# Moving one weight load behind the gathers, and one row read behind the last scatter, in a decoder layer with 32 experts

### Which function is being tuned?

```python
x = x + concat([pool_out, att_out]) @ w_out
h2 = rmsnorm(x, norm2_g)
logits = h2 @ router_w + router_b
top_v, top_i = top_k(logits, 4)            # 4 of 32 experts
gates = softmax(top_v)
for e in 32 experts:                       # on the rows of h2 routed to e
    gate, up = split(h2 @ w_gate_up[e] + b_gate_up[e])     # 1024 -> 2048
    gate, up = min(gate, 7), clip(up, -7, 7)
    y = ((up + 1) * gate * sigmoid(1.702 * gate)) @ w_down[e] + b_down[e]
x = x + sum over the 4 ranks of gates * y
out = rmsnorm(x, final_g)
```

### Which lines change?

SyncE issues the load of units 0 and 1 of expert 1 behind the landing of the three gathers, not ahead of it. TensorE gets two warm-up products ahead of the job table and two fewer at the kernel's start. At the end, rank 2 is read for tiles 0 to 2 in the early read, and only tile 3's rank 2 is late; it waits for the last scatter to land and stands between rank 3 of tiles 0 and 1 and that of tiles 2 and 3. Before, rank 2 of tiles 2 and 3 was read as soon as GpSimd had issued the last scatter.

```diff
@@ sync
             sp.dma_start(h2_rows.rearrange("(t p r) q -> t p (r q)", t=TT, p=P)[TT - 1], hbuf[:, (TT - 1) % 2, :])\
                 .then_inc(h2_last, 16)
+            for c in range(NCH):
+                sp.wait_ge(gathered_first[c], 16)
             sp.wait_ge(two_full[0], 16)
             load_two(1, 0, 1)
-            for c in range(NCH):
-                sp.wait_ge(gathered_first[c], 16)
             sp.wait_ge(ssq_done, 2 * TT)
...
-            read_rank(TOPK - 2, slice(0, TT // 2))
+            read_rank(TOPK - 2, slice(0, TT - 1))
             total = counted(njobs)
             sp.wait_ge(dn_done, total + AHEAD)
             sp.sem_inc(waited_sp, 1)
-            sp.wait_ge(handed, 1)
-            late = slice(TT // 2, TT)
-            sp.dma_start(rank_space(TOPK - 2)[:, late, :], by_rank[TOPK - 2][:, late, :]).then_inc(ranks_late, 16)
             sp.wait_ge(scattered, njobs * 32 + 32)
             for t in range(TT):
+                if t == TT // 2:
+                    sp.dma_start(rank_space(TOPK - 2)[:, TT - 1, :], by_rank[TOPK - 2][:, TT - 1, :]).then_inc(ranks_late, 16)
                 sp.dma_start(final_rank(t), by_rank[TOPK - 1][:, t, :]).then_inc(last_in[t], 16)
@@ tensor
-            for _ in range(7):
+            for _ in range(5):
                 pe.matmul(bank[7][:, 0:256], warm[:, 0:P], warm[:, 0:256], start=True, stop=True)
...
             first_chunks = pe.value_load(njobs_i[0:1, 7:8], min_val=LEAST, max_val=NCH)
+            keep_warm(2)
             job_table()
...
-                pe.wait_ge(ranks_late if k == TOPK - 2 else ranks_in[k], 16)
+                pe.wait_ge(ranks_in[k], 16)
                 for t in tail:
+                    if k == TOPK - 2 and t == TT - 1:
+                        pe.wait_ge(ranks_late, 16)
                     tail_part(t, tail_diag(t, k), ranked(k, t), False, False)
@@ gpsimd
-            pool.sem_inc(handed, 1)
```

More of the change, by code:

```diff
@@ L380, in program @@
         last_in = [sem(f"last_in{t}") for t in range(TT)]
-        handed, ranks_late = sem("handed"), sem("ranks_late")
+        ranks_late = sem("ranks_late")
         sum_done, fin_done, out_done = sem("sum_done"), sem("fin_done"), sem("out_done")
```

### Where does the old version spend its time?

One profiled execution on the slowest core, in us unless ns is written; L12 is line 12 of the kernel. 1 busy time (PEld: TensorE's weight loads), 2 busy tenths in 40 slices (PEclk: granted clock), 3 DMA queues, 4 the chain that ended last, 5 costly groups with the idle time before them and its releaser, 6 DMA issues.

```text
span 1270.6 us, 25170 instructions
## 1 busy us (share of the span) xinstructions
PE 1204.5 (95%) x8990; PEld 449.8 (35%) x8991; DVE 529.0 (42%) x1657; ACT 178.8 (14%) x333; POOL 227.8 (18%) x233
## 2 busy tenths in 40 slices
PE   9999999989999999999999998889999799988987
PEld 7744555433333323333333322223333232222222
DVE  3013232464444544444444433334444343433446
ACT  2014332211111011111110100001111011010002
POOL 0065333011111111111111111111111111110110
PEclk9999999999999999999999998999999899998999
DMA  9622210269999999999999999999999999999998
GB/s 363 271 100 87 96 59 26 116 252 382 425 422 422 424 424 424 427 424 425 426 424 426 425 425 425 425 424 425 425 425 426 424 426 424 426 425 426 424 421 310
DMA packets 46557, 456.64 MB, mean 359 GB/s; under 512 B 8170, under 2 KB 9542, under 8 KB 20798
## 3 DMA queue, kind: packets, MB, share of 16 engines
q1 hardware_dynamic: 35756, 433.24, 81.6%
q0 software_dynamic: 9424, 21.77, 4.5%
q10 hardware_dynamic: 1346, 1.21, 0.3%
HBM read 445.71 MB, written 16.81 MB: 364 GB/s over the span
## 4 chain that ended last, share of the span: by engine, by line
PE 63%; DMA 31%; DVE 3%; POOL 2%; issue 1%; SPq 1%; ACT 0%; DVEq 0%; POOLq 0%
PE bank L940 32%; DMA arena<-in_w_gate_up 23%; PE bank L968 11%; PE bank L618 6%; PE bank L700 4%; DMA arena<-in_w_down 4%; PE bank L959 3%; PE bank L644 2%; PE bank L687 1%; DMA xs<-in_x 1%; PE bank L659 1%; PE bank L673 1%; PE bank L908 1%; DVE arena L1684 1%; DMA y_rows<-hT,arena 1%
## 5 line engine op out<-in xcount | busy, mean ns | idle before, releaser
L940 PE MATMUL bank<-arena,hT 128*32 128x512 f32 x5064 | 577.1, 609 | 44.9 <-DMA arena<-in_w_gate_up 42.7
L940 PEld LDWEIGHTS bank<-arena,hT 128*32 128x32 f32 x5064 | 159.1, 112 | 431.1 <-issue 370.6
L968 PE MATMUL bank<-arena,hT 128*64 128x512 f32 x1024 | 226.8, 595 | 5.6 <-DVE hT L1696 5.6
L1292 POOL DMA_INDIRECT hT<-h_rows,arena x81 | 82.4, 1018 | 289.1 <-issue 166.2
L1194 ACT ACT_TABLE_LOAD x48 | 61.6, 1283 | 502.0 <-DVE hT L1674 501.7
L1684 DVE TENSOR_TENSOR arena<-bank,gain 128x512 f32<-128x512 f32 x80 | 55.3, 691 | 180.4 <-PE bank L940 180.4
L968 PEld LDWEIGHTS bank<-arena,hT 128*64 128x64 f32 x1024 | 70.7, 137 | 153.4 <-issue 129.6
L1327 POOL DMA_INDIRECT y_rows<-hT,arena x32 | 32.7, 1022 | 443.5 <-DVE hT L1710 223.6
L618 PE MATMUL bank<-hT,arena 128*128 128x512 f32 x224 | 101.6, 601 | 0.0
L1194 ACT ACTIVATE arena<-arena 128x256 f32<-128x256 f32 x80 | 33.3, 417 | 353.2 <-DVE arena L1686 353.2
L1714 DVE TENSOR_TENSOR hT<-bank,gain 128x512 f32<-128x512 f32 x32 | 22.1, 692 | 110.8 <-PE bank L968 110.8
(11 more groups left out here) (201 smaller groups left out, 819.1 us busy)
## 6 DMA issues: line engine op xcount, KB each, us to landing
arena<-in_w_gate_up SPq DMA_DIRECT2D x128, 2048.0 KB, 23.4
arena<-in_w_down SPq DMA_DIRECT2D x64, 2048.0 KB, 19.1
arena<-in_w_in SPq DMA_DIRECT2D x9, 1024.0 KB, 17.6
arena<-in_w_out SPq DMA_DIRECT2D x4, 1024.0 KB, 14.7
arena<-y_rows SPq DMA_DIRECT2D x2, 2048.0 KB, 28.6
arena<-bias_by_dist POOLq DMA_DIRECT2D x6, 512.0 KB, 3.9
arena<-in_x_t SPq DMA_DIRECT2D x4, 512.0 KB, 13.1
xs<-in_x SPq DMA_DIRECT2D x4, 512.0 KB, 13.8
```

Source lines behind the costliest of these rows:

```text
L940: mm = pe.matmul(bank[c][j * CH:(j + 1) * CH, :].rearrange("p (g n) -> p g n", g=2), xT[:, c, k * CH:(k + 1) * CH], w[:, :, j * Q:(j + 1) ...
L968: mm = pe.matmul(bank[3][g * 2 * CH:(g + 1) * 2 * CH, :], aT_pair[:, k].rearrange("p c s -> p (c s)"), w[:, g * 2 * Q:(g + 1) * 2 * Q], st ...
L1292: pool.indirect_dma_start(xg[:, c, :], None, h2_rows, bass.IndirectOffsetOnAxis(ap=idx_g[:, c:c + 1], axis=0), bounds_check=last_token, oo ...
```

### How long did it take before?

| | |
|---|---|
| measured, median of 3 | 1273.29 us (1271.67 to 1273.8) |
| profiled execution | 1272.41 us, span 1270.6 us |
| PE busy | 1204.5 us (95%) |
| DVE busy | 529.0 us (42%) |
| DMA, mean | 359 GB/s over the span |
| DMA in the slices from 286 us to 1239 us | 421 to 427 GB/s |

### Did it help?

New time over old: 1.0023, so close to no change.

The changed kernel took 1275.82 us (median of 20 runs, 1272.58 to 1277.6) against 1272.57 us for the kernel before in the same comparison: a ratio of 1.0023, 95% interval 1.0015 to 1.0031, some 2.9 us slower (0.0023 of 1272.57). Its profiled execution has a span of 1274.7 us, 4.1 us more than that of before.

A forecast was written before the change was run, and what follows sets the result against it. The prediction took the kernel as bound by the weight stream from about 290 us. Start plus 0.5 us, given back, and end minus 0.5 us were summed to near minus 1 us: 1272.3 us, range 1269.3 to 1274.9.

The forecast's parts named there:

- the minus 1 that it booked: Whole kernel: the prediction's sum of start and end, near minus 1 us, called no change that counts.
- The moved load costs about 0.5 us, given back: Start: second DMA hole closes (minus 2.4), first grows (plus 3); net about plus 0.5 us, given back by fewer slot waits.
- the way in which the prediction saw it slower: Start: gathers keep most of 5.73 us, first hole grows by 4.9 us against 2.4 regained; 1276 us; chance of slower 0.15.
- 1.5 to 2 us off the scatter: End: half of the 1 MB beside the 6.46 us last scatter moves ahead of it, saving 1.5 to 2 us.
- The late read stands before the reads that TensorE waits for, plus 1.2: End: the other half MB, 1.2 us at full rate, stands before the reads TensorE waits for until tile 2's rank 3.
- Half of a 3.71 us pair of products falls behind the landing: End: one tile's rank-2 products, half of a 3.71 us pair, fall behind the landing instead of ahead of it.
- The prediction's net of minus 0.5 us: End: the forecast's total for scatter, late read and rank-2 products together, minus 0.5 us.

### Why was the prediction wrong?

The prediction was 1272.3 us, no change that counts: about 0.5 us lost at the start and given back there, and 0.5 us won at the end. (These add to minus 0.5 us, not to the minus 1 that it booked.) Its end was 1.5 to 2 us off the last scatter against 1.2 us for the read that moved behind it.

The main cause: the changed order at the end makes TensorE wait 3.75 us for the one read that was put behind the scatter (tile 3's rank 2, the late read), run four more products behind it than before (twelve for eight), and run them at a lower clock. From the landing of the last scatter to the last product the kernel before took 10.43 us and the changed one 13.78 us. With the end of the change alone the kernel took 1275.77 us, 1.0019 times the kernel before (1.0007 to 1.0032), with the start alone 1272.41 us, 0.9995 times (0.9985 to 1.0004). How the loss divides between the four products and the clock is shown by traces of single executions only.

- **"The moved load costs about 0.5 us, given back": right.** The gather of job 0's rows was used 3.5 us after its issue, where it had taken 5.73 us beside the load; the first products ran at a clock of 1.00 instead of 0.50 to 0.94; the hole in the DMA moved from 280 to 284 us to 276 to 280, and by 332 us both kernels had averaged 186 GB/s. That the whole 4.9 us load would be lost, the way in which the prediction saw it slower, did not happen; that its price for that, 1276 us, is near the measured 1275.82 us is chance.
- **"1.5 to 2 us off the scatter": wrong, and taken from no row.** With the DMA nearly empty beside it (70, 29 and 18 GB/s in its last three microseconds) it took 6.20 us, against 6.46 us with the 1 MB read of before beside it; in the other executions it took 6.32 us with that read and 6.07 to 6.21 us without it. The read beside it had cost it 0.1 to 0.4 us. This was the only gain that the prediction booked at the end. The Trainium skill, DMA: Bandwidth & Descriptors, "Anatomy of one DMA — SWDGE (gpsimd) path", says that the fixed part of a transfer, about 2.0 us, is mostly completion latency and not data movement. The fit that the Trainium skill gives there would make it an estimate of 2.6 us for at most 256 KB (from its 2.0 us and 436 GB/s). The 6.20 us of this trace is far above it, and the measurement decides; that the time hardly moved with the load fits a fixed part, but no run here shows what fills it.
- **"The late read stands before the reads that TensorE waits for, plus 1.2": in the wrong place.** In the changed order TensorE waits for the late read itself, and that landed 6.78 us after the scatter, only 0.1 us later than tile 2's rank 3 had before (6.67). With the late read issued ahead of all others the landing of tile 2's rank 3 moved by 2.0 us, from 6.67 to 8.69 us.
- **"Half of a 3.71 us pair of products falls behind the landing": named and then not added.** The prediction's net of minus 0.5 us is its scatter gain and its read alone. The four products are 1.85 us (half of 3.71) at full clock. Adding them would have turned its own sum to slower.
- **The clock at the end: put at nothing.** The prediction saw the clock at the start and not here. The kernel before idled 1.73 us in that place and kept its clock at 1.00. The changed one idled 3.75 us, and its clock was granted at 0.50, 1.2 GHz, in the three microseconds that followed. Twelve products took 6.95 us there, 1.39 us more than 1.5 times 3.71; with the end of the change alone they took 8.49 us, 2.9 us more. The Trainium skill, TensorE: Matmul & The Clock Gate, "What's actually happening", says that the throttled state is the default and that activity releases it. The tail of the changed kernel agrees, at 0.50 behind its wait of 3.75 us, and so does that of the kernel with two spare products, whose result nobody uses, put into the wait, at 1.00; the execution with the start alone doesn't agree as simply, at 0.50 from 1249 to 1251 us with TensorE busy throughout. Two spare products took 1.2 us from the tail of their execution (12.56 for 13.78 us), and the kernel with them took 1.0004 times the kernel before (0.9995 to 1.0013); with four spare products it was 0.9999 (0.9990 to 1.0008).

The sum in the two profiled executions: the scatter was issued 0.96 us later (1249.12 for 1248.16), landed 0.26 us sooner relative to that, and the tail grew by 3.35 us: 0.1 for the landing, 1.85 for the four products, 1.39 for the clock. That is 4.05 us of the 4.1. The end, forecast at minus 0.5 us, was so plus 3.1 us in these two executions. The 0.96 us lies in the weight stream: the last expert's weights that TensorE waited for came at 1230.39 us for 1229.42, while in five other kernels with the changed start they came at 1229.32 to 1229.91 us. So it is not the start of the change, but spread between executions.

What stays open is the share of the clock over many runs. The profiled executions put it at 1.2 to 2.9 us, the ratios of the timed runs with and without two spare products at some 2.4 us (0.0019 of 1273). But the clock also falls ahead of the scatter, and not in every execution: behind the wait for the last expert's weights 48 products took 7.05 us in the profiled executions of the kernel before, the changed one, that with the end alone and that with the late read issued first (waits of 3.0 to 3.3 us), and 5.36 us with the start alone (3.04 us) and in the three with spare products (1.5 to 1.6 us). These 1.69 us come before any spare product, so not all that the timed runs gained need come from the filled wait, and no run here tells the two apart.

### What carries over to other kernels?

Behind the last landing, count what each engine must still do, not only when its data come: a read moved behind the last scatter takes its products with it, and they are paid at the clock that the wait before them leaves. A wait ahead of the last products can cost more than its own length: behind one of 3.7 us twelve products took 1.4 us longer than at full clock, and 2.9 us in another execution. Spare products in the wait are a cheap test of that, if the traces are compared ahead of the wait as well. A low clock ahead of a wait can be covered by it: with the start alone the clock was at 0.50 from 1249 to 1251 us, and the tail stayed at 10.61 us. A transfer should be expected to gain from an emptier DMA only what a trace of it beside less traffic shows.

### What did the hardware show that was not expected?

The last scatter took 6.32 and 6.46 us in two executions with the 1 MB read beside it, and 6.07 to 6.21 us in five without it. A wait of about 3 us for weights does not always lower the clock: behind 3.02 us the kernel before was granted 0.50 and 48 products took 7.05 us, behind 3.04 us the kernel with the start alone kept 1.00 and they took 5.36 us. A read of 512 KB put ahead of four others of its size delayed the third of those, tile 2's rank 3, by 2.0 us, though at the 424 GB/s of the weight stream it is 1.2 us of data: in the first microseconds of these reads the DMA was busy for 0.79 to 0.93 of the time but moved only 156 to 270 GB/s, as these stretches of the run with the late read first show.

```profile
1255.00:1256.00 1.00, 1.00 (x4) 0.50 (x3) 1.00 (x2) 0.00 (x0) 0.00 (x0) 1.00 0.79 156
1256.00:1257.00 1.00, 1.00 (x4) 0.26 (x2) 1.00 (x1) 0.00 (x0) 0.00 (x0) 1.00 0.91 270
1257.00:1258.00 1.00, 0.33 (x1) 0.00 (x0) 0.04 (x1) 0.00 (x0) 0.00 (x0) 1.00 0.90 254
1258.00:1259.00 1.00, 0.33 (x1) 0.30 (x2) 0.00 (x0) 0.00 (x0) 0.00 (x0) 1.00 0.93 266
```
